# First weight chunk multiplied by halves of a new operand, and the last expert's sums and output transposes taken apart into pieces

## The chip, the cores and the metric

The kernel runs on one NeuronCore of a Trainium2 chip. The metric is the time of one execution on the device, in microseconds (us). Beside the times there is a profile: one execution recorded instruction by instruction, with the clock that TensorE was granted. The engines are named as the profile names them: PE is TensorE (PEld its weight loads), DVE is VectorE, ACT is ScalarE, POOL is GpSimd and SP is SyncE, which here issues DMAs.

## What is computed

The reference is one inference step of a two-layer decoder. 256 prompt tokens and 8 sample tokens go through the same weights, 264 tokens in all. Cut to what matters here:

```python
for l in range(2):
    mod = silu(c) @ w_mod[l] + b_mod[l]                   # shifts, scales and gates sh1, sc1, g1, sh2, sc2, g2
    h = rmsnorm(x, mix_pre_g[l]) * (1 + sc1) + sh1
    z, xbc, dt_raw, u, v, ga, gb = split(h @ w_in[l])
    ya = ssd_branch(z, xbc, dt_raw, ...)                  # Mamba-2 scan, gated group norm
    yb = chunk_mlp_branch(gelu(u), gelu(v), ...)
    merged = sigmoid(ga) * (ya @ w_ssd_out[l]) + sigmoid(gb) * (yb @ w_cmlp_out[l])
    x = x + g1 * rmsnorm(merged @ w_o[l], mix_post_g[l])
    h = rmsnorm(x, ffn_pre_g[l]) * (1 + sc2) + sh2
    f = swiglu(h, ...) if l == 0 else moe_swiglu(h, ...)  # layer 1: top 2 of 8 experts
    x = x + g2 * rmsnorm(f, ffn_post_g[l])
return x (prompt), x (samples), new states
```

Everything is float32.

## The kernel before

**Layout.** Activations lie with the model dimension on the partitions: `x`, `hf` (scratch), `facc` (sum over the experts) are 128 partitions x 8 tiles x 264 tokens. The outputs are wanted with tokens as rows, so at the end `x` is turned by PE through an identity `ident` into PSUM and copied to `xtok`, from which DMAs store it. (The profile names a tile by the first tensor in its memory, so `xtok` stands there as xraw and `yshi` as cst.)

**Products.** A float32 product is made of three faster products of split operands: operand and weight are each cut into a high part and the rest (`xhi`, `xlo`; `whi`, `wlo`), and PE sums whi x xhi, whi x xlo and wlo x xhi in PSUM. A weight matrix comes in chunks of 1024 x 256 (1 MB). SP loads a chunk into `raw`, ACT copies its high part (L350, in layer 1's experts L372), DVE subtracts (L355, L377). `products` (L402) runs one chunk on PE: two output tiles (`outs`, one for the chunk `dt`), eight k tiles each, so 16 matmuls for each of the three products. Where the operand itself is new (`ready` is given), ACT makes `xhi` in two halves of four k tiles (L1313 or L1326) and DVE `xlo` likewise (L1699); PE waits for the half it needs. That happens nine times: for `dt`, `cmlp_out`, `ssd_out` and `w_o` in both layers and for the first gate chunk of layer 0's FFN. In these chunks PE goes through all k tiles of the first output tile against whi, then the second's, then wlo, then whi x xlo, so behind the four matmuls of the first half it waits for the second half.

**Order.** Each engine runs its program in order and meets the others at semaphores (`wait_ge`, `then_inc`). Nothing reorders.

**Layer 1's experts.** If no expert has more than 128 tokens, a branch (`roomy`) takes the tokens of one expert together, runs the expert on them, and scatters the result back by matmuls with `pickT`: DVE and ACT make `yshi` and `yslo` (L1645, L2300), PE multiplies them (`scatter`, L1198) into two PSUM banks `yo`, and DVE adds the banks to `facc` (L2264, `added`). There are four scatter rounds, one for every two tiles, and all use the same two banks, so a round waits for the addition before it. For seven of the eight experts this lies beside the next expert's products. For the last it stands alone.

**The end.** Behind the branch: ACT squares `facc` in halves (L1299), DVE folds the squares of each half from four tiles to two (L1686), PE sums over the partitions with a matrix of ones (`sum_tiles`, L763), ACT takes the root (L1305), DVE the reciprocal (L1694), DVE scales by it and by the gate `g2` and adds to `x` (L1739 to L1746), PE turns 24 blocks of `x` (L1285), DVE copies them (L2319), and POOL stores them with three DMAs (L748, L749). Each step waits for the whole of the one before it, save for the halves.

Of the kernel before, what the change touches and what calls it, by code (L numbers as in the profile page):

```python
# [18 lines left out]
sq_ready sq_folded ssq_ready root_ready h_act h_ready xs_hi xs_lo mod_ready a_exp  # L19
# [12 lines left out]
ys_hi ys_ready scattered scat_added moe_done  # L32
route_arg y_normed merged y_turned y_copied y_out dve_chain""".split()


def hybrid_ssd_chunkmlp_moe_step(nc, A, O):
# [88 lines left out]
    with ctx:  # L125
# [142 lines left out]
        yo = psum[:, 3:5, :]  # L268
        msf = ms[:, :, :].rearrange("p b n -> p (b n)")
# [132 lines left out]
        def products(pe, n, slot, pair, first, last, hi, lo, cols, nk=KT, tiles=MT, ready=None, between=None):  # L402
# [5 lines left out]
            def against_hi(w, first, last, wait=False):  # L408
                for j, out in enumerate(outs):
                    for k in range(nk):  # L410
                        if wait and j == 0 and k % HT == 0:
                            pe.wait_ge(sem["xs_hi"], 2 * ready - 1 + k // HT)
# [4 lines left out]
            def against_lo(last, wait=False):  # L417
                for j, out in enumerate(outs):
                    for k in range(nk):
                        if wait and j == 0 and k % HT == 0:  # L420
                            pe.wait_ge(sem["xs_lo"], 2 * ready - 1 + k // HT)
                        ins = pe.matmul(out, whi[slot][:, k, j * P:(j + 1) * P], lo(k), start=False,  # L422
                                        stop=last and k == nk - 1)
                return ins

            against_hi(whi, first, False, bool(ready))
            if not ready:
                against_lo(False)
# [3 lines left out]
            ins = against_hi(wlo, False, last and not ready)  # L432
            if ready:
                ins = against_lo(last, True)
            ins.then_inc(sem["w_used"], 1)
# [92 lines left out]

        def xs(part):
# [5 lines left out]
        PAIRS = [slice(k, k + MT) for k in range(0, KT, MT)]  # L535

# [16 lines left out]
        def _(sp):  # L553
# [8 lines left out]
            for l in range(L):  # L562
# [77 lines left out]
                with sp.Else():  # L640
# [10 lines left out]
                    behind_first(E - 1, True)  # L651
        @block.gpsimd
        def _(pool):
# [92 lines left out]
            pool.wait_ge(sem["y_copied"], 3)  # L746
            for c in range(NQ):
                pool.dma_start(O["y_p"][0, c * Q:(c + 1) * Q, :], xtok[:, c * D:(c + 1) * D]).then_inc(sem["y_out"], 16)  # L748
            pool.dma_start(O["y_s"][:, 0, :], xtok[0:B, NQ * D:(NQ + 1) * D]).then_inc(sem["y_out"], 16)  # L749
            pool.wait_ge(sem["y_out"], 16 * (NQ + 2))  # L750
# [8 lines left out]
        def _(pe):  # L759
# [5 lines left out]

            def keep_busy(count):
# [4 lines left out]
            def norm(v):  # L771
                if v == 4 * L:
                    for c in range(2):
                        pe.wait_ge(sem["sq_folded"], c + 1)
# [1580 lines left out]
```

## Time and profile before

| | us |
|---|---|
| three timed runs | 1833.31, 1833.51, 1833.87 (median 1833.51) |
| the profiled execution's own time | 1828.2 |
| its span, from the first to the last instruction | 1826.4 |
| PE busy | 1730.2 (95%) |
| DVE busy | 1338.7 (73%) |
| ACT busy | 1047.6 (57%) |
| chain of waits that ended last | PE 83%, DVE 9%, ACT 5% |

The chain of waits follows the program back from its last instruction, at each step to what released it. Its shares say whose work set the end. Busy time is time in which an engine worked at anything, on the chain or not. The granted clock is a share of TensorE's full speed: 1.00 is 2.4 GHz and 0.50 is 1.2 GHz, and these are its only two levels; a value between them is a mean over the stretch.

### The profile page before, as it was taken

Reading aid. Unit: us, or ns where it says so; the run is one execution under the profiler, and the core shown is the slowest. Engines: PE = TensorE matmul, PEld = TensorE weight load, DVE = VectorE, ACT = ScalarE, POOL = GpSimd, SP = SyncE. Lnnn points to the kernel's source line nnn. Section 1 sums busy time; section 2 is a strip of 40 time slices with the busy share of each in tenths; the row PEclk is TensorE's granted clock in tenths of the full one; section 3 lists DMA queues with packets and bytes.
Section 4 is the critical chain, followed back from the end, with each engine's and each line's share of the span. In section 5 each row is a group of like instructions: output and inputs, shape, how many; then the busy total and the mean of one; then the engine's idle time right before and its main releaser. Section 6 shows DMA issues by size and latency. Waiting matters only on the chain.

```text
span 1826.4 us, 33624 instructions
## 1 busy us (share of the span) xinstructions
PE 1730.2 (95%) x13288; PEld 1616.7 (89%) x13288; DVE 1338.7 (73%) x1414; ACT 1047.6 (57%) x1107; POOL 66.8 (4%) x110
## 2 busy tenths in 40 slices
PE   6999997999999999998898999999999999999994
PEld 4888997989999899998788989898999999898993
DVE  3867868554444588967657888788887888788984
ACT  2455744443334446655446767677776777677771
POOL 5001100000000001100010000000000000000000
PEclk8999998999999999999988999999999999999996
DMA  9999742468885357753319999999999999999980
GB/s 283 284 289 326 216 138 73 144 194 281 284 276 167 100 162 226 237 163 116 127 47 290 356 346 353 315 327 352 347 346 302 353 347 354 311 340 352 347 291 25
DMA packets 379499, 465.11 MB, mean 255 GB/s; under 512 B 10403, under 2 KB 351603, under 8 KB 379378
## 3 DMA queue, kind: packets, MB, share of 16 engines
q1 hardware_dynamic: 372370, 441.65, 74.0%
q0 software_dynamic: 6720, 20.86, 3.7%
q8 instruction: 81, 1.33, 0.3%
q10 hardware_dynamic: 304, 1.08, 0.2%
q14 instruction: 24, 0.20, 0.0%
HBM read 452.84 MB, written 10.92 MB: 254 GB/s over the span
## 4 chain that ended last, share of the span: by engine, by line
PE 83%; DVE 9%; ACT 5%; issue 2%; DMA 1%; POOL 0%; SPq 0%; DVEq 0%; ACTq 0%; POOLq 0%
PE psum L413 20%; PE psum L422 10%; PE psum L1224 9%; PE psum L1227 9%; PE psum L1222 9%; PE psum L1246 4%; PE psum L1247 4%; PE psum L1250 4%; PE psum L462 2%; PE psum L763 2%; DVE wlo L355 2%; PE psum L1181 1%; PE psum L1198 1%; ACT whi L350 1%; PE psum L1207 1%
## 5 line engine op out<-in xcount | busy, mean ns | idle before, releaser
L377 DVE TENSOR_TENSOR wlo<-raw,whi 128x2048 fp32r<-128x2048 f32 x219 | 501.7, 2292 | 104.9 <-ACT whi L372 104.0
L372 ACT ACTIVATE whi<-raw 128x2048 fp32r<-128x2048 f32 x219 | 418.3, 1911 | 29.2 <-PE psum L1250 28.1
L355 DVE TENSOR_TENSOR wlo<-raw,whi 128x2048 fp32r<-128x2048 f32 x113 | 258.7, 2290 | 182.0 <-ACT whi L350 182.0
L350 ACT ACTIVATE whi<-raw 128x2048 fp32r<-128x2048 f32 x113 | 216.4, 1915 | 86.5 <-PE psum L413 46.5
L413 PE MATMUL psum<-xhi,whi 128*128 128x264 f32 x1584 | 225.9, 296 | 33.1 <-ACT xhi L1313 21.1
L413 PEld LDWEIGHTS psum<-xhi,whi 128*128 128x128 f32 x1584 | 207.0, 194 | 52.5 <-issue 39.5
L413 PE MATMUL psum<-xhi,wlo 128*128 128x264 f32 x1584 | 215.8, 290 | 0.0
L422 PE MATMUL psum<-xlo,whi 128*128 128x264 f32 x1584 | 208.3, 284 | 0.0
L1222 PE MATMUL psum<-whi,hghi 128*128 128x256 f32 x1408 | 202.2, 286 | 3.8 <-issue 3.0
L413 PEld LDWEIGHTS psum<-xhi,wlo 128*128 128x128 f32 x1584 | 203.2, 192 | 0.0
L422 PEld LDWEIGHTS psum<-xlo,whi 128*128 128x128 f32 x1584 | 199.0, 189 | 0.0
L1224 PE MATMUL psum<-whi,hglo 128*128 128x256 f32 x1408 | 197.1, 282 | 0.0
L1227 PE MATMUL psum<-wlo,hghi 128*128 128x256 f32 x1408 | 196.9, 282 | 0.0
L1222 PEld LDWEIGHTS psum<-whi,hghi 128*128 128x128 f32 x1408 | 179.8, 189 | 5.3 <-issue 4.9
L1227 PEld LDWEIGHTS psum<-wlo,hghi 128*128 128x128 f32 x1408 | 181.0, 191 | 0.0
L1224 PEld LDWEIGHTS psum<-whi,hglo 128*128 128x128 f32 x1408 | 180.9, 191 | 0.0
L1246 PE MATMUL psum<-whi,gthi 128*128 128x512 f32 x352 | 139.5, 396 | 0.0
L1247 PE MATMUL psum<-whi,gtlo 128*128 128x512 f32 x352 | 138.1, 392 | 0.0
L377 DVE TENSOR_TENSOR wlo<-hf,whi 128x2048 fp32r<-128x2048 f32 x44 | 100.9, 2293 | 20.4 <-ACT whi L372 20.3
L1250 PE MATMUL psum<-wlo,gthi 128*128 128x512 f32 x352 | 95.0, 392 | 0.0
L372 ACT ACTIVATE whi<-hf 128x2048 fp32r<-128x2048 f32 x44 | 84.3, 1915 | 12.7 <-PE psum L1250 6.5
L1250 PEld LDWEIGHTS psum<-wlo,gthi 128*128 128x128 f32 x352 | 66.2, 188 | 14.5
(378 smaller groups left out, 1905.1 us busy)
## 6 DMA issues: line engine op xcount, KB each, us to landing
raw<-in_exp_wd_dram SPq DMA_DIRECT2D x76, 1024.0 KB, 5.1
raw<-in_exp_wg_dram SPq DMA_DIRECT2D x72, 1024.0 KB, 6.6
raw<-in_exp_wu_dram SPq DMA_DIRECT2D x72, 1024.0 KB, 6.8
raw<-in_w_in_dram SPq DMA_DIRECT2D x52, 1024.0 KB, 5.4
raw<-in_w_mod_dram SPq DMA_DIRECT2D x17, 1024.0 KB, 5.5
hf<-in_exp_wu_dram SPq DMA_DIRECT2D x16, 1024.0 KB, 6.7
hf<-in_exp_wg_dram SPq DMA_DIRECT2D x16, 1024.0 KB, 6.9
hf<-in_exp_wd_dram SPq DMA_DIRECT2D x12, 1024.0 KB, 5.3
```

The costliest lines, as they stand in the source:

```text
L350: act.activation(whi[slot], raw[slot], ACT.Copy).then_inc(sem["hi_ready"], 1)
L355: dve.tensor_tensor(wlo[slot], raw[slot], whi[slot].bitcast(F32), ALU.subtract) \
L372: act.activation(whi[j % R3], raw6[slot], ACT.Copy).then_inc(sem["hi_ready"], 1)
L377: dve.tensor_tensor(wlo[j % R3], raw6[slot], whi[j % R3].bitcast(F32), ALU.subtract) \
L413: ins = pe.matmul(out, w[slot][:, k, j * P:(j + 1) * P], hi(k), start=first and k == 0, stop=last and k == nk - 1)
L422: ins = pe.matmul(out, whi[slot][:, k, j * P:(j + 1) * P], lo(k), start=False, stop=last and k == nk - 1)
L1222: pe.matmul(out, hghi[:, k, half, :], whi[s][:, k, :], start=k == 0, stop=False)
L1224: pe.matmul(out, hglo[:, k, half, :], whi[s][:, k, :], start=False, stop=False)
L1227: ins = pe.matmul(out, hghi[:, k, half, :], wlo[s][:, k, :], start=False, stop=k == KT - 1)
L1246: pe.matmul(out, gthi[:, f, :], wh[:, cols], start=d == 0 and f == 0, stop=False)
L1247: pe.matmul(out, gtlo[:, f, :], wh[:, cols], start=False, stop=False)
L1250: ins = pe.matmul(out, gthi[:, f, :], wl[:, cols], start=False, stop=f == FT - 1)
```

## The change

There are three parts.

1. `products` gets `in_parts` for the chunks with `ready`: with the first half of `xhi` PE runs whi and wlo against it for both output tiles (16 matmuls, 8 for `dt`), then the same with the second half, then whi x xlo by halves. The wait for `wlo` comes ahead of the second group of matmuls.
2. ACT's load of the table for the square root stands ahead of the gated norm's squares (L1510) instead of behind them.
3. The end moves into the branch, once in each arm. The scatter rounds of the last expert get bank pairs of their own (`last_of`; the fourth uses the first's again). The squares go by pairs of tiles behind each addition, without the fold, and PE sums all eight tiles. `x` is no longer added to on DVE: PE sums it in PSUM, x times `ident` (`turn_x`) plus scaled `facc` times `ident` (`add_turned`), by ordinary matmuls instead of transposes. DVE's scaling by the root's reciprocal and by `g2` is one instruction for each tile and each 128 tokens. ACT and DVE share the copies, and SP stores in place of POOL: the first 128 tokens by themselves, then the others and the samples.

```diff
-            against_hi(whi, first, False, bool(ready))
-            if not ready:
-                against_lo(False)
+            def in_parts():
+                for p, ks in enumerate(x_parts(ready)):
+                    pe.wait_ge(sem["xs_hi"], x_before(ready) + p + 1)
+                    for w in (whi, wlo):
+                        if p == 0 and w is wlo:
+                            pe.wait_ge(sem["lo_ready"], n + 1)
+                        for j, out in enumerate(outs):
+                            for k in range(KT)[ks]:
+                                pe.matmul(out, w[slot][:, k, j * P:(j + 1) * P], hi(k), start=w is whi and k == 0, stop=False)
+                for p, ks in enumerate(x_parts(ready)):
+                    pe.wait_ge(sem["xs_lo"], x_before(ready) + p + 1)
+                    for j, out in enumerate(outs):
+                        for k in range(KT)[ks]:
+                            ins = pe.matmul(out, whi[slot][:, k, j * P:(j + 1) * P], lo(k), start=False, stop=k == KT - 1)
+                return ins
...
+            def out_of(c, k):
+                rows = Q if c < NQ else B
+                return psum[0:rows, 2 * c + k // 4, (k % 4) * P:(k % 4 + 1) * P]
+            def turn_x(c):
+                for k in range(KT):
+                    pe.matmul(out_of(c, k), x[:, k, tokens_of(c)], ident[:, :], start=k % 4 == 0, stop=False)
+            def add_turned(c, half, last):
+                for k in range(KT)[half]:
+                    ins = pe.matmul(out_of(c, k), facc[:, k, tokens_of(c)], ident[:, :], start=False, stop=k % 4 == 3)
+                if last:
+                    ins.then_inc(sem["y_turned"], 1)
+            def outputs():
+                norm(4 * L)
+                pe.wait_ge(sem["scat_added"], ADDED + 3)
+                turn_x(1)
+                for half, ks in enumerate(HALVES):
+                    pe.wait_ge(sem["x_ready"], 8 * L - 4 + half + 1)
+                    add_turned(0, ks, half == 1)
+                pe.wait_ge(sem["scat_added"], ADDED + 4)
+                turn_x(NQ)
+                pe.wait_ge(sem["x_ready"], 8 * L - 4 + 3)
+                add_turned(NQ, slice(0, KT), True)
+                for half, ks in enumerate(HALVES):
+                    pe.wait_ge(sem["x_ready"], 8 * L - 4 + 3 + half + 1)
+                    add_turned(1, ks, half == 1)
...
                         if last:
                             pe.wait_ge(sem["gw_ready"], 2 + e)
+                            turn_x(0)
+                            pe.wait_ge(sem["ys_ready"], 1 + E)
                             for s in range(4):
-                                scatter(s, E)
+                                if s == 3:
+                                    pe.wait_ge(sem["scat_added"], ADDED + 1)
...
+                act.preload_act_table(ACT.Sqrt)
                 for g, ks in enumerate(HALVES):
                     act.wait_ge(sem["samp_done"], G * l + g + 1)
                     act.activation(zs[:, ks, :], hf[:, ks, :], ACT.Square).then_inc(sem["gate_sq"], 1)
-                act.preload_act_table(ACT.Sqrt)
...
+                dve.wait_ge(sem["root_ready"], v)
+                for c, toks in enumerate((slice(0, Q), slice(Q, T))):
+                    then(dve.reciprocal(rs[:, 0, toks], rs[:, 0, toks]))
...
+                    for ks in HALVES:
+                        for t in range(KT)[ks]:
+                            ins = dve.scalar_tensor_tensor(out=src[:, t, toks], in0=src[:, t, toks], scalar=g[:, t, 0:1],
+                                                           in1=rs[:, 0, toks], op0=ALU.mult, op1=ALU.mult)
+                        ins.then_inc(sem["x_ready"], 1)
...
+            sp.wait_ge(sem["y_first"], 1)
+            sp.dma_start(O["y_p"][0, 0:Q, :], xtok[:, 0:D]).then_inc(sem["y_rows_out"], 16)
+            sp.wait_ge(sem["y_copied"], 3)
+            sp.dma_start(O["y_p"][0, Q:S, :], xtok[:, D:2 * D]).then_inc(sem["y_rows_out"], 16)
+            sp.dma_start(O["y_s"][:, 0, :], xtok[0:B, NQ * D:(NQ + 1) * D]).then_inc(sem["y_rows_out"], 16)
```

What stands on PE around the first chunk of `ssd_out` in layer 0, before (zs are the squares of the gated norm, hT the state that is turned behind the chunk):

```order
L763 MATMUL psum<-zs,ones 128x264 x4
L413 MATMUL psum<-xhi,whi 128x264 x16
L413 MATMUL psum<-xhi,wlo 128x264 x16
L422 MATMUL psum<-xlo,whi 128x264 x16
L1070 MATMUL psum<-ident,hT 128x128 x8
```

The first row is 8 matmuls for each output tile, one tile behind the other. In the changed kernel:

```order
L793 MATMUL psum<-zs,ones 128x264 x4
L418 MATMUL psum<-xhi,whi 128x264 x8
L418 MATMUL psum<-xhi,wlo 128x264 x8
L418 MATMUL psum<-xhi,whi 128x264 x8
L418 MATMUL psum<-xhi,wlo 128x264 x8
L423 MATMUL psum<-xlo,whi 128x264 x16
L1138 MATMUL psum<-ident,hT 128x128 x8
```

The matmuls are the same 48; the half of those against wlo that needs only the first half of xhi now stands ahead of the wait for the second half, which comes before the third row instead of inside the first.

The end of DVE's program before, behind its last weight split and the branch (mod holds the gate, rs the reciprocal root):

```order
L1686 TENSOR_TENSOR hf<-hf 128x528 x2
L1694 RECIPROCAL rs<-rs 128x264
L1739 TENSOR_TENSOR facc<-facc,rs 128x1056
L1740 TENSOR_TENSOR facc<-facc,mod 128x4x8
L1743 SCALAR_TENSOR_TENSOR x<-facc,mod,x 128x256 x4
L1746 TENSOR_TENSOR x<-x,facc 128x4x8
L1739 TENSOR_TENSOR facc<-facc,rs 128x1056
L1740 TENSOR_TENSOR facc<-facc,mod 128x4x8
L1743 SCALAR_TENSOR_TENSOR x<-facc,mod,x 128x256 x4
L1746 TENSOR_TENSOR x<-x,facc 128x4x8
L2319 COPY xraw<-psum 128x1024 x2
L2319 COPY xraw<-psum 8x1024
```

Everything up to the copies goes by halves of the tiles and writes x. In the changed kernel:

```order
L1816 RECIPROCAL rs<-rs 128x128
L1824 SCALAR_TENSOR_TENSOR facc<-facc,mod,rs 128x128 x8
L1816 RECIPROCAL rs<-rs 128x136
L1818 TENSOR_TENSOR facc<-facc,rs 128x8x8
L1819 TENSOR_TENSOR facc<-facc,mod 128x8x8
L1824 SCALAR_TENSOR_TENSOR facc<-facc,mod,rs 128x128 x8
L2398 COPY xraw<-psum 8x1024
L2401 COPY xraw<-psum 128x512
```

The folds and the additions to x are gone, the work goes by 128 tokens instead of by halves of the tiles, and three quarters of the prompt's copies went to ACT.

The end of PE's program inside the branch, behind the last scatter product, in the changed kernel (facc, scaled, takes the place of the updated x):

```order
L1347 MATMUL psum<-pickT,yslo 128x264
L793 MATMUL psum<-hf,ones 128x264 x8
L808 MATMUL psum<-ident,x 128x128 x8
L813 MATMUL psum<-ident,facc 128x128 x8
L808 MATMUL psum<-ident,x 8x128 x8
L813 MATMUL psum<-ident,facc 8x128 x8
L813 MATMUL psum<-ident,facc 128x128 x8
```

All of it stands inside the branch. Before, PE had behind the branch:

```order
L1274 UNCONDITIONAL_BRANCH
L763 MATMUL psum<-hf,ones 128x264 x4
L1285 MATMUL psum<-ident,x 128x128 x16
L1285 MATMUL psum<-ident,x 8x128 x8
L125 UNCONDITIONAL_BRANCH
```

The sums grew from four tiles to eight, and 24 transposes became 48 matmuls, of which eight (`turn_x(0)`) stand ahead of the last scatter and 40 behind the sums.

## Rows read from the trace of the kernel before

**Rows 1.** The page: the span.

```profile
span 1826.4 us, 33624 instructions
```

**Rows 2.** Timeline of the end: start, duration, engine, line, output<-input, count, idle before and releaser.

```profile
1789.67 1.28 DVE L2300 SCALAR_TENSOR_TENSOR yslo<-psum,weight,cst 128x1024 fp32r<-128x1024 f32 x1 [5.10 <-ACT cst L1645]
...
1791.06 0.56 PE L1198 MATMUL psum<-pickT,cst 128*128 128x264 f32 x1 [2.57 <-issue]
...
1792.31 0.70 DVE L2264 TENSOR_TENSOR facc<-facc,psum 128x528 f32<-128x528 f32 x1 [1.35 <-PE psum L1198]
...
1798.45 0.70 DVE L2264 TENSOR_TENSOR facc<-facc,psum 128x528 f32<-128x528 f32 x1 [1.34 <-PE psum L1198]
1799.24 2.06 ACT L1299 ACTIVATE hf<-facc 128x1056 f32<-128x1056 f32 x2 [9.60 <-DVEq L2312]
...
1801.12 3.63 PE L763 MATMUL psum<-hf,ones 128*128 128x264 f32 x8 [2.71 <-DVE hf L1686]
...
1804.79 0.48 ACT L1305 ACTIVATE rs<-psum,eps 128x264 f32<-128x264 f32 x1 [2.19 <-PE psum L763]
1805.30 1.80 DVE L1694 RECIPROCAL rs<-rs 128x264 f32<-128x264 f32 x1 [3.27 <-ACT rs L1305]
...
1813.44 5.05 PE L1285 MATMUL psum<-ident,x 128*128 128x128 f32 x24 [8.69 <-DVE x L1746]
...
1817.15 2.59 DVE L2319 COPY xraw<-psum 128x1024 f32<-128x1024 f32 x2 [0.41 <-PE psum L1285]
1820.04 1.11 POOL L748 DMA_DIRECT2D out_y_p_dram<-xraw  x2 [868.02 <-DVE xraw L2319]
```

**Rows 3.** DMA issues of the end: count, size each, median us to landing.

```profile
out_y_p_dram<-xraw POOLq DMA_DIRECT2D x2, 512.0 KB, 3.4
```

**Rows 4.** Busy time by stretch at the end; the third value from the end is PE's clock.

```profile
1788.00:1790.80 2.80, 0.49 (x3) 0.05 (x1) 1.12 (x1) 1.11 (x1) 0.00 (x0) 0.98 0.01 3
1791.00:1799.00 8.00, 4.96 (x16) 3.76 (x16) 2.67 (x4) 0.00 (x0) 0.00 (x0) 0.50 0.01 2
```

**Rows 5.** Timelines elsewhere: operations of the kinds that the new end uses.

```profile
368.01 4.18 PE L769 MATMUL psum<-ident 128*128 128x128 f32 x36
...
372.11 0.64 ACT L1296 ACTIVATE hf<-x 128x528 f32<-128x528 f32 x1 [3.42 <-DVE x L1735]
...
615.29 3.72 PE L763 MATMUL psum<-hf,ones 128*128 128x264 f32 x16
...
833.02 2.16 DVE L2076 SCALAR_TENSOR_TENSOR hf<-xc,spx,psum 128x128 f32<-128x128 f32 x8 [1.21 <-PE psum L939]
```

**Rows 6.** Timelines of first chunks: PE going on with the second half, and one weight split.

```profile
311.27 3.01 PE L413 MATMUL psum<-xhi,whi 128*128 128x264 f32 x12 [2.09 <-ACT xhi L1313]
...
333.58 2.29 DVE L355 TENSOR_TENSOR wlo<-raw,whi 128x2048 fp32r<-128x2048 f32 x1 [0.56 <-ACT whi L350]
...
339.99 3.00 PE L413 MATMUL psum<-xhi,whi 128*128 128x264 f32 x12 [0.65 <-ACT xhi L1313]
...
386.43 1.74 PE L413 MATMUL psum<-xhi,whi 128*128 128x264 f32 x12 [1.32 <-ACT xhi L1326]
...
637.26 1.25 PE L413 MATMUL psum<-xhi,whi 128*128 128x264 f32 x4 [1.31 <-ACT xhi L1326]
```

**Rows 7.** Busy time behind four first chunks, columns as in rows 4.

```profile
311.30:316.00 4.70, 4.70 (x21) 4.70 (x22) 4.67 (x4) 1.72 (x1) 0.00 (x0) 0.50 0.00 0
340.10:343.40 3.30, 3.30 (x15) 3.30 (x16) 2.76 (x2) 1.63 (x1) 0.00 (x0) 0.50 0.10 33
825.00:828.20 3.20, 3.20 (x16) 3.20 (x16) 3.20 (x4) 2.56 (x3) 0.00 (x0) 0.51 0.07 20
875.80:879.10 3.30, 3.30 (x15) 3.30 (x16) 3.27 (x3) 1.64 (x1) 0.00 (x0) 0.50 0.01 2
```

**Rows 8.** Timeline of the gated norm in layer 1.

```profile
865.33 2.32 PE L763 MATMUL psum<-zs,ones 128*128 128x264 f32 x8
865.72 1.28 ACT L1511 ACT_TABLE_LOAD   x1
```

## What the change is predicted to do

> **What bounds the kernel now.** I read the chain of waits first: over nearly all of the program it runs on PE, back to back. A gain can therefore come only where PE idles, where its clock is halved, or at the end, where the chain leaves PE. Then I read the timeline of the end. From PE's last expert product (1791.06 less 2.57 of idle, 1788.49) to the end of the span at 1826.4 the steps stand in single file [rows 1, 2]: the split of the expert's output, four scatter rounds, squares, sums, root, scaling, turns, copies, stores. That is 37.9 us with each engine mostly idle. PE's clock is full just ahead of it and half through the rounds [rows 4]. Last, the timeline of the first chunks: behind four matmuls PE waits for the second half of xhi, 2.09 us for ssd_out, 1.32 for the FFN, 1.31 for dt, 0.65 for w_o [rows 6], and behind some of them it runs a stretch at half clock [rows 7].
>
> **The end, step by step.** All times are on the profiled run's scale.
>
> The turn of x for the first 128 tokens is 8 float32 products. 18 such products took 4.18 us at full clock [rows 5], 0.23 each, so 1.9 us. They fit into PE's 2.57 us ahead of the scatter, which go on until yslo is made (1789.67 + 1.28) [rows 2]: cost nothing. Were that cover gone, they would cost 1.9.
>
> Scatter. Before, a round is 1.25 us of PE (1791.06 to 1792.31, at half clock) and 0.70 of DVE, from the first to the last addition 6.14 apart, done at 1799.15 [rows 2]. With banks of their own PE runs on and DVE is the bound: about 0.75 until the first four products are through at full clock (between 0.6 and the 1.25 of half clock), then four additions of 0.70, done at 1794.6. The new wait, of the fourth round for the first addition, ends at 1792.5, as PE is through with the third.
>
> Squares and sums. ACT squares a pair of tiles in 0.64 [rows 5] right behind its addition; the first is there at 1793.2. PE then sums eight tiles where it summed four. Eight took 3.72 at full clock [rows 5], so 1796.9, where before the sums ended at 1801.12 + 3.63 = 1804.75 [rows 2]. DVE's folds (1.4 us) are traded for 1.8 of PE, which is hidden only in part. This is 7.8 us gained.
>
> Scaling. Root 0.48, then the reciprocal of 128 of 264 columns, 1.80 x 128/264 = 0.87 [rows 2]: 1798.3. A scalar-tensor-tensor on 128x128 takes 2.16/8 = 0.27 [rows 5]; four are done at 1799.4, eight at 1800.5. For the rest DVE needs 0.93 + 0.4 + 2.16 and is done at 1804.0. PE meanwhile: the turn of x for the second 128 tokens, 1796.9 to 1798.8; facc's first half 1799.4 to 1800.3, its second 1800.5 to 1801.4; then 24 products without a wait, 24 x 0.23 = 5.6, to 1807.0. So behind the sums PE, with 40 products of 9.3 us, is the bound, not DVE. Before, scaling and turns ran from 1804.79 to 1818.5 (13.44 + 5.05) [rows 2].
>
> The Trainium skill (FP8 and Floating Point Precision, TensorE Precision Notes) says that true float32 takes four passes through the array. Worked out from it, an estimate: 4 x 128 columns at 2.4 GHz are 0.21, and the end would come 0.7 us sooner; the trace's 0.23 decides.
>
> Copies and stores. ACT and DVE each copy 512 columns, half of 2.59/2 [rows 2], 0.65, with 0.2 for the way out of PE: 1807.8. Before, the last copy ended at 1819.74 and the span 6.66 later [rows 1, 2]. Now the last store is half as large, and SP issues it, whose queue has held nothing since the last weight; the store of the first 128 tokens is long out. No row shows a store from SP. Its bounds are 3.4 us, the landing of one such store [rows 3], and the old 6.66; I take 5.3, since the wait for the program's end stays. End of the span 1813.1, **13.3 us earlier**.
>
> The Trainium skill (DMA: Bandwidth & Descriptors, Latency and other measured facts) gives about 0.6 us to the first byte for a DMA issued on SP and about 1 us for one issued on POOL. By it the end would come 0.4 us sooner still; no row shows it.
>
> **The first chunks.** PE gains what it idles now before the second half, as far as the matmuls pulled ahead fill it: 12 for a chunk of two tiles, 4 for dt. 12 took 1.74 us at full and 3.01 at half clock [rows 6], more than each wait of those chunks; for dt 4 x 0.145 = 0.58 bounds it. Two ssd_out chunks 2 x 2.09, two of w_o 2 x 0.65, the FFN 1.32, two of dt 2 x 0.58; cmlp_out hardly waits. **8.0 us**. The new wait for wlo should cost nothing: the split for w_o's first chunk was done at 333.58 + 2.29 = 335.9, and PE came to the chunk four matmuls before 339.99 less 0.65 [rows 6]; DVE's program has this split ahead of the xlo of the same operand in all nine. Each product with xlo comes sooner after the second half, by what was pulled ahead, yet still 16 matmuls behind it (2 us), which covers one subtraction of half an operand. From these chunks on the program is PE's, so I let the gain pass through; the weight loads are released by splits that move along.
>
> **The clock.** Behind four of these chunks PE ran 4.70, 3.30, 3.20 and 3.30 us at half clock [rows 7]; at full clock that work takes half, so 7.2 us are lost there. With the gap filled PE is busy longer ahead of the fall or comes back sooner. Bounds 0 and 7.2; I take **3.6**, for nothing in the rows says which of the four go.
>
> **The table load.** In layer 1 the sums of the first half are through about 866.4, the table load ends at 867.0 [rows 8]. Ahead of the squares it lies in a long idle time of ACT. Gain between 0 and 0.6, I take **0.4**; nothing for layer 0.
>
> **Sum.** 13.3 + 8.0 + 3.6 + 0.4 = 25.3 us. The profiled execution took 1828.2, the median is 1833.51; taking that difference as the same after, 1833.5 - 25.3 = **1808.2**. Own range: the store at 6.66 and nothing from clock and table make 1813.6; the store at 3.4, all of the clock and 0.6 of the table make 1802.5.
>
> **Rivals.**
> 1. *The first chunks' gains don't pass through* (the change doesn't do what it says there): PE comes sooner, but DVE's and ACT's splits or the loads are next late by as much. For it: DVE is busy without a break behind ssd_out's chunk (4.67 of 4.70) [rows 7]. Against it: PE works without a break there too. Only the end is left: 1833.5 - 13.3 = 1820.2.
> 2. *The end runs at half clock*, if PE's remaining idle time (0.7 us before the scatter, 0.6 before facc) is enough for it to fall as it does now [rows 4]. Eight sums then cost 8 x 3.63/4 = 7.3, from about 1794.8 to 1802.1. 40 products cost at least twice a transpose, 2 x 5.05/24 = 0.42 [rows 2], 16.8 us, and the rest 6.2: 1825.1, a gain of 1.3. With 8.0 + 0.4 the time is 1823.8. Against it: PE idled 2.57 us where the clock fell, and now a quarter of that.
> 3. *Slower: at half clock a product of 128 columns costs what one of 264 columns in the sums costs, 3.63/4 = 0.91* [rows 2], because its weight load sets the pace. Then the 40 products behind the sums take 36.4 and the end comes at 1844.7, 18.3 late; less 8.4 the time is 1843.4. It decides from (1826.4 + 8.4 + 3.7 - 1802.1 - 6.2)/40 = 0.76 us a product, where 0.42 is the nearest row. It needs the clock of rival 2 as well.
>
> **How the numbers follow.** About 0.2% (3.7 us) is what a measurement of this kernel can tell from no change. The forecast gets 0.75, rival 1 0.08, rival 2 0.10, rival 3 0.04; 0.03 is left for a gain that is eaten up to within 0.2%. The range goes from 1801.5, a little under the forecast's own, to 1821, past rival 1, and leaves rivals 2 and 3 out. Faster is the forecast with rivals 1 and 2: 0.93; the same 0.03; slower 0.04.
>
> **What would show it.** In the profile after: additions to facc 0.7 apart behind the last expert; clock 1.00 from the scatter on; 16 records of sums in some 3.7 us; PE without a break behind them; about 17 us from the first scatter product to the last copy, where it was 28.7, and some 5 from there to the end. In the first chunks no idle time before the second half save for dt and ssd_out, and fewer stretches at half clock behind them. The prediction is wrong if the clock is 0.50 at the end, if PE waits for wlo in a first chunk, or if chunks behind a first chunk begin with a new wait as long as the old one.

## The result, and the profile after

The changed kernel takes 1801.84 us in the median of four executions (1799.38 to 1805.66), the kernel before 1833.69 beside it: 0.9824 of it, with a 95% interval of 0.9804 to 0.9845. On the 1833.5 of the prediction that is 1801.2, a gain of 32 us. The sign and the parts were right, the size was not: 25.3 were forecast, and the result lies a hair under the low end of the range (1801.5). A later comparison beside other kernels gave 0.9837 (0.9822 to 0.9852).

The profiled execution has its own time of 1799.38. The first lines of its page (span, granted clock in 40 slices, and the chain by engine):

```profile
span 1797.7 us, 33789 instructions
...
PEclk8999998999999999999988999999999999999999
...
PE 85%; DVE 7%; ACT 5%; issue 2%; DMA 1%; SPq 0%; ACTq 0%; DVEq 0%
```

The span fell from 1826.4 [rows 1] by 28.7 us. PE's last expert product now ends at 1773.16 + 1.10 = 1774.26 where it ended at 1788.49, so 14.2 us came ahead of the end and 14.5 in it. The end, in the timeline of the changed kernel (columns as in [rows 2]):

```profile
1773.16 1.10 PE L1318 MATMUL psum<-wlo,gthi 128*128 128x512 f32 x4
1774.10 1.95 PE L808 MATMUL psum<-ident,x 128*128 128x128 f32 x16
...
1776.78 0.39 PE L1347 MATMUL psum<-pickT,cst 128*128 128x264 f32 x1 [0.74 <-DVE yslo L2380]
...
1777.58 2.55 DVE L2344 TENSOR_TENSOR facc<-facc,psum 128x528 f32<-128x528 f32 x4 [0.85 <-PE psum L1347]
...
1779.11 3.80 PE L793 MATMUL psum<-hf,ones 128*128 128x264 f32 x16
1782.74 1.95 PE L808 MATMUL psum<-ident,x 128*128 128x128 f32 x16
...
1785.64 2.21 PE L813 MATMUL psum<-ident,facc 128*128 128x128 f32 x16 [0.95 <-DVE facc L1824]
...
1789.53 3.89 PE L813 MATMUL psum<-ident,facc 128*8 128x128 f32 x32
...
1793.45 0.69 DVE L2401 COPY xraw<-psum 128x512 f32<-128x512 f32 x1 [0.77 <-PE psum L813]
1794.17 0.36 SPq L683 DMA_DIRECT2D out_y_p_dram<-xraw  x1
1794.58 0.36 SPq L684 DMA_DIRECT2D out_y_s_dram<-xraw  x1
```

The four additions, 6.84 us from the start of the first to the end of the last [rows 2], are one run of 2.55; the turn of x fills PE's wait ahead of the scatter down to 0.74; 16 records of sums take 3.80 (a float32 product stands in the trace as two records). The windows of busy time (columns as in [rows 4]) show the clock, full through the end where it was 0.50, and two first chunks, `ssd_out` of layer 0 and `w_o` behind it:

```profile
308.10:312.20 4.10, 4.09 (x18) 4.10 (x19) 4.06 (x7) 1.92 (x2) 0.00 (x0) 0.50 0.00 0
312.50:316.00 3.50, 3.50 (x31) 3.50 (x31) 3.47 (x4) 0.67 (x1) 0.00 (x0) 1.00 0.00 0
335.70:341.50 5.80, 5.80 (x48) 5.80 (x49) 4.92 (x4) 2.89 (x2) 0.00 (x0) 1.00 0.34 120
...
1776.70:1794.20 17.50, 15.66 (x112) 13.56 (x112) 11.08 (x27) 4.59 (x7) 0.00 (x0) 1.00 0.08 33
```

PE is busy without a break in both chunks; in `ssd_out` the clock falls within the 4.53 us of waiting ahead of the chunk (first row of the next view), and is back before the chunk ends. The first chunks of the changed kernel in its timeline (`ssd_out` of layer 0, FFN, then `dt` of layer 1; they answer to [rows 6]):

```profile
308.11 2.10 PE L418 MATMUL psum<-xhi,whi 128*128 128x264 f32 x8 [4.53 <-ACT xhi L1384]
...
379.00 1.21 PE L418 MATMUL psum<-xhi,whi 128*128 128x264 f32 x8 [1.42 <-ACT xhi L1397]
...
381.06 1.24 PE L418 MATMUL psum<-xhi,whi 128*128 128x264 f32 x8
...
628.36 0.72 PE L418 MATMUL psum<-xhi,whi 128*128 128x264 f32 x4 [1.42 <-ACT xhi L1397]
...
630.41 1.25 PE L418 MATMUL psum<-xhi,whi 128*128 128x264 f32 x4 [0.85 <-ACT xhi L1397]
```

Where a chunk has two output tiles, the second half follows with no idle time; `dt` of layer 1, with one, keeps 0.85 us of its 1.31. From the first matmul of each chunk to the first matmul behind it, in the two traces:

| first chunk | before | after | less by | of it PE's wait |
|---|---|---|---|---|
| dt, layer 0 | 6.14 | 5.66 | 0.48 | 0.79 |
| cmlp_out, layer 0 | 6.40 | 5.96 | 0.44 | 0.15 |
| ssd_out, layer 0 | 10.93 | 7.88 | 3.05 | 2.09 |
| w_o, layer 0 | 8.36 | 5.87 | 2.49 | 0.65 |
| FFN | 7.59 | 6.12 | 1.47 | 1.32 |
| dt, layer 1 | 6.00 | 5.38 | 0.62 | 0.46 |
| cmlp_out, layer 1 | 7.99 | 5.99 | 2.00 | 0.15 |
| ssd_out, layer 1 | 10.42 | 7.67 | 2.75 | 2.20 |
| w_o, layer 1 | 6.80 | 5.90 | 0.90 | 0.66 |
| sum | | | 14.2 | 8.5 |

Of the other 5.7 us, 4.7 are work that ran at half clock: in the nine chunks PE was busy 25.3 us at half clock before and 16.0 after. The last 1.0 no row places. Outside the chunks gains and losses nearly cancel: 2.3 gained at the sums over v of layer 1 and 0.6 in the gated norm, 1.2 lost ahead of 100 us, 1.3 in the scan of layer 1, 0.9 in the routing, all but the gated norm (part 2) places that the change does not touch. So two traces explain 28.7 us. The timed executions differ by 32, and the experiments had to find the other 3.

### The profile page after: what moved, and what is told of

It is laid out like the page before. It is cut to its first block, busy times and chain, and to the rows that moved or that the text cites. A ratio compares the mean times of both kernels' runs of the same rounds, so it can differ in the third digit from the quotient of the medians.

```text
span 1797.7 us, 33789 instructions
## 1 busy us (share of the span) xinstructions
PE 1729.2 (96%) x13368; PEld 1618.9 (90%) x13368; DVE 1333.5 (74%) x1416; ACT 1049.6 (58%) x1111; POOL 64.9 (4%) x107
## 4 chain that ended last, share of the span: by engine, by line
PE 85%; DVE 7%; ACT 5%; issue 2%; DMA 1%; SPq 0%; ACTq 0%; DVEq 0%
PE psum L429 18%; PE psum L1292 9%; PE psum L1295 9%; PE psum L1290 9%; PE psum L436 9%; PE psum L1314 5%; PE psum L1315 4%; PE psum L1318 4%; PE psum L418 2%; PE psum L477 2%; PE psum L793 2%; PE psum L1249 1%; DVE wlo L356 1%; ACT whi L351 1%; PE psum L1275 1%
## 5 line engine op out<-in xcount | busy, mean ns | idle before, releaser
L429 PE MATMUL psum<-xhi,whi 128*128 128x264 f32 x1456 | 199.8, 290 | 0.0
L429 PEld LDWEIGHTS psum<-xhi,whi 128*128 128x128 f32 x1456 | 185.2, 190 | 15.2 <-issue 13.8
L429 PE MATMUL psum<-xhi,wlo 128*128 128x264 f32 x1456 | 194.6, 286 | 0.0
L436 PE MATMUL psum<-xlo,whi 128*128 128x264 f32 x1456 | 190.9, 284 | 0.0
L429 PEld LDWEIGHTS psum<-xhi,wlo 128*128 128x128 f32 x1456 | 182.4, 188 | 0.0
L436 PEld LDWEIGHTS psum<-xlo,whi 128*128 128x128 f32 x1456 | 182.4, 188 | 0.0
L378 DVE TENSOR_TENSOR wlo<-hf,whi 128x2048 fp32r<-128x2048 f32 x44 | 100.9, 2292 | 20.0 <-ACT whi L373 19.9
L1686 ACT ACTIVATE gthi<-psum 128x256 f32 (+1 forms) x88 | 33.9, 385 | 78.4 <-PE psum L1275 78.4
```

Source lines behind the costliest of these rows:

```text
L378: dve.tensor_tensor(wlo[j % R3], raw6[slot], whi[j % R3].bitcast(F32), ALU.subtract) \
L429: ins = pe.matmul(out, w[slot][:, k, j * P:(j + 1) * P], hi(k), start=first and k == 0, stop=last and k == nk - 1)
```

## The experiments

**The parts alone.** E1 is the kernel before with part 1, E2 the changed kernel without parts 1 and 2.

```diff
 E1, on the kernel before
-            against_hi(whi, first, False, bool(ready))
-            if not ready:
-                against_lo(False)
+            if ready:
...
+                in_parts().then_inc(sem["w_used"], 1)
+                return
+            against_hi(whi, first, False)
+            against_lo(False)
...
```

> The kernel before with part 1 of the change alone: the first chunk by halves of its operand, the end and the table load as before. Theory 1 (the first chunks gave what the trace of the changed kernel shows there, 8 to 9 us of PE's waits and 4 to 5 us of work that no longer runs at half clock): 13 to 14 us under the kernel before, about 1819.7 where that takes 1833.5. Theory 2 (only PE's waits came back, and the stretches at half clock fell elsewhere by chance): 8.5 us, about 1825. Rival of the prediction (the gains do not pass through): within 2 us of the kernel before. In layer 1's gated norm the sums and the table load should stand as before (sums 2.3 us, load 1.28 behind the squares) and the first ssd_out chunk start as late behind them as before.

> The changed kernel with the first chunks and the table load put back as before, so only the new end is left. Theory 1 (the parts add up): from the last product of the last expert to the end of the span 23.7 us as in the changed kernel, where it was 37.9; 14.2 us under the kernel before, about 1819.3 where that takes 1833.5. Theory 2 (the end runs at full clock only because the program ahead of it moved): the granted clock falls to 0.5 in the end in some of it and the gain is under 10 us. First chunks as before: PE waits 2.1 us inside ssd_out's, 1.3 inside the FFN's.

E1: 1815.61 us (four executions within 1.2 us) against 1833.98, ratio 0.9895 (0.9878 to 0.9911), a gain of 19 us (16 to 22), more than either theory had. Its turns of the loop over the experts, which get a part of their own below, are as before (1.3 and 1.1 us of waiting, where the kernel before has 1.6 and 1.4). E2: 1820.25, ratio 0.992 (0.9903 to 0.9937), 14.7 us (12 to 18), as theory 1 had it: its end takes 23.5 us and stays at full clock. The parts add up, and rival 1 of the prediction falls. What was too small is the first chunks.

E1 also settles the table load, which it leaves behind the squares. ACT in the gated norm of layer 1 of E1, and PE's sums:

```profile
854.35 1.28 ACT L1525 ACT_TABLE_LOAD   x1
855.58 1.94 PE L777 MATMUL psum<-zs,ones 128*128 128x264 f32 x8
...
856.67 0.48 ACT L1528 ACTIVATE rs<-psum,eps 128x264 f32<-128x264 f32 x1 [1.03 <-PE psum L777]
```

The load is over 1.0 us before the root's input is there, and from the sums to the `ssd_out` chunk E1 takes 6.47 us, as the changed kernel does; the kernel before, in its first trace, took 7.06. Which of the two is late here depends on how PE stands to ACT at that moment. Part 2 has no gain of its own that these runs show.

**Second traces of both kernels.** E5 is the kernel before, E8 the changed one, both unchanged.

> The kernel before, unchanged, to see a second trace of it. The first comparison took 18 to 19 us for the first chunks alone, and the two first traces show only 13 to 14 of it. Theory 1 (the execution that the prediction was made from had fewer stretches at half clock than the usual one): a span near 1832 and a mean granted clock of 0.965 to 0.968, where the first trace has 1826.4 and 0.972, with 3 to 6 more stretches at half clock, most of them behind a first chunk's wait for its second half (ssd_out, w_o, cmlp_out, dt). Theory 2 (the clock's stretches stay where they are, and what differs is transfers in the first 250 us): the same stretches as in the first trace within one, and the time lies ahead of 260 us.

> The changed kernel, unchanged, for a second trace and more executions beside the others. Theory 1 (its executions differ by which of the remaining waits the clock falls behind): 1799 to 1806, mean clock 0.979 to 0.981, the end of 23.7 us at full clock as in the first trace. Theory 2 (its first trace was an unusually good one, as that of the kernel before was): a median over 1804 and a clock under 0.979.

E5: 1831.67 us, span 1829.7, clock 0.969; 10 us more at half clock than in the first trace, in two further stretches and one longer one; one of the two lies in the first chunk of `cmlp_out` of layer 0. The same stretch of the two traces of the same kernel, first E5, then the first trace:

```profile
261.60:264.60 3.00, 3.00 (x14) 3.00 (x15) 3.00 (x4) 2.99 (x3) 0.00 (x0) 0.50 0.39 136
```

```profile
261.60:264.60 3.00, 3.00 (x27) 3.00 (x26) 3.00 (x3) 2.12 (x2) 0.00 (x0) 1.00 0.01 3
```

The chunk took 7.95 us here and 6.40 there; another 1.3 us of the 3.3 between the spans lie ahead of 100 us. That is theory 1 in kind, with fewer stretches and a shorter span than it asked for. So the code alone does not settle behind which waits the clock falls; it differs from execution to execution. Over the 42 executions of the kernel before that stood beside these runs:

| mean clock | executions | mean time, us |
|---|---|---|
| 0.971 and 0.972 | 3 | 1829.5 |
| 0.969 | 5 | 1830.5 |
| 0.968 | 9 | 1832.5 |
| 0.967 | 9 | 1833.2 |
| 0.966 | 9 | 1834.5 |
| 0.965 | 5 | 1836.0 |
| 0.962 and 0.964 | 2 | 1839.4 |

The trace that the prediction was made from has 0.972 and 1828.2: one execution of the 42 was faster. E8, as theory 1 had it: 1802.8, clock 0.978 to 0.981, the end again at full clock. The changed kernel's eight executions lie between 1799.4 and 1805.7, its first trace again the fastest, but only 2.8 under their median.

The eight traces without fillers can be set side by side for the nine first chunks, each summed over the nine. Three have them in the old order (both traces of the kernel before, E2), five in the new one (both of the changed kernel, E1, E3, E4):

| the nine first chunks, us | old order | new order | less by |
|---|---|---|---|
| length, mean (range) | 72.1 (70.6 to 73.4) | 56.4 (56.1 to 57.1) | 15.7 |
| of it PE's waits | 9.3 | 0.9 | 8.4 |
| PE busy at half clock, mean (range) | 28.7 (25.3 to 31.8) | 16.3 (15.1 to 18.1) | 12.4, worth 6.2 |

So the clock gives some 6 us inside the first chunks, and the chunks together 15.7, just under E1's interval of 16 to 22. What E1's 19 have beyond it, 3 to 4 us, these traces do not place.

**The clock by itself.** E6 leaves the order of the kernel before and fills PE's waits with products of the identity.

```diff
+            FILL = {1: 2, 3: 4, 4: 2, 5: 5, 6: 5, 8: 4, 9: 2}
...
                         if wait and j == 0 and k % HT == 0:
+                            if k:
+                                fill(acc[:, 2 * pair + 1, 0:P], FILL.get(ready, 0))
                             pe.wait_ge(sem["xs_hi"], 2 * ready - 1 + k // HT)
```

> The kernel before with filler products (identity times identity, into a PSUM bank that is not yet in use) in PE's waits for the second half of the new operand: 2 for dt of layer 0 and for w_o, 4 for ssd_out, 5 for the FFN and for dt of layer 1, 0.23 us each at full clock. No useful matmul moves, so the waits themselves (8.5 us) stay. Theory 1 (about half of what part 1 gave is work behind these waits that ran at half clock): 4 to 10 us faster than the kernel before, mean clock 0.970 or more where it is 0.967. Theory 2 (the gain is in the matmuls pulled ahead alone): within 2 us of the kernel before.

1827.67 us, ratio 0.9965 (0.9951 to 0.998), 6.4 us faster (4 to 9), clock 0.971 to 0.975: theory 1. Matmuls that compute nothing made the kernel faster, since the useful ones behind them run at full clock: in E6's trace the stretches in the first chunks of `w_o` of layer 0 and `dt` of layer 1 are gone. In the same trace the experts, which it does not touch, take 819.6 us from their first matmul to the start of the last scatter, where the kernel before takes 814.8; if that holds for its timed executions, the clock's share is nearer to 11.

**The waits by themselves.** E9 and E10 hold the clock on both sides. E10 (the same as E7, below) is the changed kernel with fillers in its larger waits; E9 the same with the first chunks in the old order and fillers between the halves too.

```diff
 E9, on E10
+        INSIDE = {1: 2, 3: 8, 4: 2, 5: 5, 6: 5, 8: 8, 9: 2}
...
-                in_parts().then_inc(sem["w_used"], 1)
-                return
...
+            against_hi(whi, first, False, bool(ready))
```

> The kernel of e7 with the first chunks in the order of before the change, and fillers also in the wait for the second half (2 for dt of layer 0 and w_o, 8 for ssd_out, 5 for the FFN and dt of layer 1). The clock should now hold on both sides of the comparison with e7, so what is left between the two is PE's waits alone. Theory 1 (the term of the waits was sized right and the rest of part 1's gain is the clock): 6.5 to 9.5 us slower than e7, mean clock within 0.002 of e7's. Theory 2 (the matmuls pulled ahead save more than the waits that the trace of before shows, for instance in the chunks that follow): 12 us slower or more at the same clock. Rival of the prediction (the gain does not pass through): under 3 us.

> The kernel of e7 again, beside e9 on the same chip: 1791 to 1796, mean clock 0.988 to 0.990.

E10: 1792.49. E9: 1809.76, 17.3 us slower at the same clock (0.989), far past theory 1's 6.5 to 9.5 and within theory 2's 12 or more. But the traces put only part of it into the first chunks: the experts, the same code in both, take 823.6 us in E9 and 813.7 in E10. PE at the turns of the loop over the experts, first E9, then E10:

```profile
1172.34 1.23 PE L1297 MATMUL psum<-whi,hghi 128*128 128x256 f32 x8 [2.88 <-issue]
...
1175.79 0.62 PE L1299 MATMUL psum<-whi,hglo 128*128 128x256 f32 x3 [1.63 <-issue]
...
1384.99 0.62 PE L1299 MATMUL psum<-whi,hglo 128*128 128x256 f32 x3 [2.20 <-issue]
```

```profile
1161.71 1.21 PE L1308 MATMUL psum<-whi,hghi 128*128 128x256 f32 x8 [0.98 <-issue]
...
1366.35 1.22 PE L1308 MATMUL psum<-whi,hghi 128*128 128x256 f32 x8 [0.95 <-issue]
```

"issue" is a wait for which the timeline names no releaser. In E9 PE waits twice at a turn, the second time in the middle of a chunk whose operands are all there. E11 and E12 put four fillers more into a wait of PE, which only moves the code behind them.

```diff
 E11 on E9, E12 on E6
-        BUSY = (18, 22)
+        BUSY = (18, 26)
```

> The kernel of e9 with four more of the fillers that already stand behind each norm's sums (26 for 22, in a wait of PE), which moves all that follows in PE's program. In e9's trace the experts take some 9 us more than in e10's, in waits named issue at the turns of the loop over experts (2.88 and 1.63 us, 3.08 and 2.20) where e10 has 0.98 and 0.95. Theory 1 (those waits hang on where the loop lies in the program, not on the first chunks): the turns come back to 1 to 1.6 us and the time to 1799 to 1803. Theory 2 (they come from the order of the first chunks, through what is queued behind): the turns and the time stay as in e9, 1808 to 1811.

> The kernel of e6 with the same four fillers more behind each norm's sums. In e6's trace the experts took 819.5 us from the first expert's first matmul to the last scatter, in all other traces but e9's 814 to 815. Theory 1 (that hangs on where the loop lies in the program): the experts take 814 to 815 us again, and the kernel is 10 to 12 us faster than the kernel before, about 1821 to 1823. Theory 2 (fillers cost the experts something in any place): 1825 to 1829 as e6, 4 to 8 us faster.

E11: 1802.35 us, 7 us faster than E9 (9.5 by the ratios to the kernel before) for four matmuls more at each of the norms; its waits at the turns are 1.27 and 0.96 and its experts take 813.9. E12: 1840.51, not the 1821 to 1823 of theory 1 but 13 us slower than E6 and slower than the kernel before (ratio 1.0039, 1.0024 to 1.0054). Its profiled execution is the fastest of its eleven; the experts take 827.7 us there, 8 more than in E6's, and the other 5 are in no trace. The turns:

```profile
1178.04 0.38 PE L1230 MATMUL psum<-whi,hghi 128*128 128x256 f32 x1 [2.81 <-issue]
1180.76 1.86 PE L1230 MATMUL psum<-whi,hghi 128*128 128x256 f32 x7 [2.34 <-issue]
...
1389.60 0.38 PE L1230 MATMUL psum<-whi,hghi 128*128 128x256 f32 x1 [2.87 <-issue]
1392.61 1.86 PE L1230 MATMUL psum<-whi,hghi 128*128 128x256 f32 x7 [2.63 <-issue]
```

The same edit took the second wait away in one kernel and brought one of 2.3 and 2.6 us to the other. So these waits go with where the loop lies in PE's program and not with the first chunks; that much is shown.

The traces also show what PE waits for. The pages of the profile list a queue of the kind "instruction", q8. It moves 16 KB at a time, once for some 260 instructions of PE (weight loads counted) where the program runs straight on, so these are PE's own instructions. Ten microseconds around the second turn, from 2.9 us ahead of PE's wait (packets, MB, share of the DMA engines), first E9, then E10:

```profile
q8 instruction: 3, 0.05, 3.1%
```

```profile
q8 instruction: 2, 0.03, 1.4%
```

At each of the 28 turns in the fourteen traces PE's first matmul starts 1.8 to 2.5 us behind the end of the last of these transfers. At the turns of E9 and E12 two of them run side by side, 1.4 to 2.3 us each instead of 1.1, and inside the chunk PE waits for the next one too: it goes on 1.3 to 1.6 us behind its end. By these times PE waits for its own instructions, though no run changed that alone. Why the transfers fall so at one place of the program and not at another stays open. In the kernels before and after the turns are alike (814.8 and 814.3 us of experts in the first traces), so at most half a us of the 28.7 comes from there.

With E11 in E9's place the waits cost 9.9 us by the medians and 8 by the ratios of the two comparisons; E9's 17.3 less the experts' 9.9 are 7.4. The prediction's 8.0 for PE's waits stands.

**The cover ahead of the scatter.** E3 moves the turn of x behind the scatter.

```diff
-                            turn_x(0)
                             pe.wait_ge(sem["ys_ready"], 1 + E)
...
                                 ins.then_inc(sem["scattered"], 1)
+                            turn_x(0)
                             outputs()
```

> The changed kernel with the turn of x for the first 128 tokens moved behind the last scatter, so PE idles about 2.7 us ahead of the scatter as it did before the change. Theory 1 (those 16 records keep PE's clock up, and their place costs nothing): the clock falls to 0.5 behind the idle time, the sums take some 7 us instead of 3.8, and the end grows by 4 to 11 us from 23.7. Theory 2 (the clock would hold anyway, what counts is that PE no longer waits between the rounds): clock 1.00, the end grows by the 1.9 us of the turn alone, to about 25.6.

Its timeline, and a window behind the scatter's start:

```profile
1778.62 0.36 PE L1346 MATMUL psum<-pickT,cst 128*128 128x264 f32 x1 [2.62 <-DVE yslo L2380]
```

```profile
1778.70:1782.00 3.30, 3.30 (x16) 3.30 (x17) 2.00 (x3) 1.29 (x2) 0.00 (x0) 0.53 0.00 0
```

E3 is one execution, of 1805.66 us. The clock falls behind the 2.62 us of idle time, as rival 2 had it, and is full again when the sums start (16 records in 3.73 us); PE's largest wait behind it is 0.95. From the last expert product to the last copy E3 takes 22.9 us where the changed kernel takes 19.9. So 3.0 is the price of the cover: 2.0 for the turn on the path, 1.0 for the scatter at half clock. Neither theory had it whole: the clock does hang on the cover, but a fall costs one stretch and not the end. (Its stores took 5.0 us in this one execution, 3.5 to 3.7 in the seven other traces with SP's stores.)

**The stores.** E4 issues the same three stores from POOL.

```diff
-            sp.dma_start(O["y_p"][0, Q:S, :], xtok[:, D:2 * D]).then_inc(sem["y_rows_out"], 16)
...
+            pool.dma_start(O["y_p"][0, Q:S, :], xtok[:, D:2 * D]).then_inc(sem["y_rows_out"], 16)
...
```

> The changed kernel with the three stores of the end issued by POOL, at the same points and of the same size. From the end of the last copy to the end of the span the changed kernel takes 3.56 us, the kernel before 6.66. Theory 1 (what came sooner is the issuing queue): about 5 us or more, and each issue on POOL takes over 0.5 us. Theory 2 (what came sooner is that only one large store is left behind the last copy): 3.6 to 4.2 us.

```profile
span 1802.6 us, 33789 instructions
...
1795.29 0.69 DVE L2401 COPY xraw<-psum 128x512 f32<-128x512 f32 x1 [0.77 <-PE psum L813]
1796.27 0.55 POOL L777 DMA_DIRECT2D out_y_p_dram<-xraw  x1 [4.67 <-DVE xraw L2401]
1796.82 0.52 POOL L778 DMA_DIRECT2D out_y_s_dram<-xraw  x1
```

E4 is one execution, of 1804.64 us. From the last copy (1795.98) to the end: 6.62 us, against 3.56 with SP and 6.66 before, where two large stores stood there instead of one. Theory 1: the queue decides, the size does nothing. The first issue starts 0.3 us later, the two issues take 0.3 more, and some 2.5 of the 3.1 us come behind them. The Trainium skill (DMA: Bandwidth & Descriptors, Latency and other measured facts) gives about 0.6 us to the first byte from SP's kind of queue and about 1 us from POOL's; the sign agrees, but at the end of a program the difference in these traces is 3.1.

**A faster version.** E7 is the changed kernel with fillers in the remaining waits, and the samples' rows added on DVE.

```diff
+        FILL = {2: 6, 3: 18, 4: 5, 5: 5, 6: 5, 7: 6, 8: 18, 9: 5}
...
+                fill(pe, acc[:, 2 * pair, 0:P], FILL.get(ready, 0))
                 in_parts().then_inc(sem["w_used"], 1)
...
+                fill(pe, acc[:, 2 * (q % 2), 0:P], 15)
                 y_and_state(1)
...
-                turn_x(NQ)
...
```

> The changed kernel with two things more. Filler products of identity by identity in PE's remaining waits: ahead of the first half of the operand (6 for cmlp_out, 18 for ssd_out, 5 for w_o, the FFN and dt of layer 1), ahead of the scan's mix (15), ahead of the sums over v in layer 1 (7) and in the routing (5, 10 and 6). And the 8 samples' rows are added on DVE, so that PE turns them with 8 products instead of 16. Theory 1 (each stretch of 3.4 us at half clock costs 1.7 us): five or more of the seven stretches between 280 and 960 us gone, mean clock 0.985 or more, 6 to 10 us from the clock and 1.8 from the end, about 1791 to 1795 where the changed kernel takes 1802. Theory 2 (a filler that is still running when the operand comes costs what it saves): within 2 us of the changed kernel but for the 1.8 of the end, about 1800.

1792.54 us, ratio 0.9788 (0.9768 to 0.9807), and again 0.9785 as E10: 10 us faster than the changed kernel beside it, clock 0.988 to 0.990, as theory 1 had it. PE in `ssd_out`'s first chunk of layer 0, and the window of the scan ahead of it:

```profile
304.90 4.18 PE L407 MATMUL psum<-ident 128*128 128x128 f32 x36
309.22 1.24 PE L426 MATMUL psum<-xhi,whi 128*128 128x264 f32 x8
...
312.62 1.24 PE L426 MATMUL psum<-xhi,whi 128*128 128x264 f32 x8 [1.20 <-ACT xhi L1402]
```

```profile
287.50:296.00 8.50, 8.16 (x98) 7.35 (x97) 8.18 (x7) 5.22 (x5) 0.00 (x0) 1.00 0.03 4
```

All stretches at half clock between 100 and 930 us are gone; those of the first 100 us and of the routing are left. Here the 18 fillers give little: the chunk takes 7.37 us instead of 7.88, since at full clock PE is through with its 16 matmuls early and waits 1.20 for ACT. The samples gave 1.0 of the 1.8 expected: PE now waits 0.62 for DVE's addition of them.

## Why the prediction was right, and where it was wrong

The steps of the end against the trace, in us behind PE's last expert product:

| | predicted | measured |
|---|---|---|
| last addition to facc | 6.1 | 5.9 |
| sums done | 8.4 | 8.7 |
| last product | 18.5 | 19.2 |
| last copy | 19.3 | 19.9 |
| end of the span | 24.6 | 23.4 |

- **The end, right.** Its mechanism is as forecast: DVE bounds the scatter, PE the rest, the clock is full. The 40 products took 9.73 us of PE with 0.95 of waiting among them, where 9.3 and 0.6 were put down.
- **The store, mis-sized.** 5.3 was taken between 3.4 and 6.66 "since the wait for the program's end stays"; 3.56 was measured. E4 shows that the old 6.66 was POOL's, so the lower bound was the one to take. Product and store together make the end 14.5 instead of 13.3.
- **The first chunks, right.** 8.0 for the waits, 8.5 in the table, 7.4 to 9.9 at a clock held on both sides. The gain passes through, no chunk behind waits anew, and `wlo` cost nothing.
- **The clock, the step that failed.** The mechanism was right and the term too small: 3.6 was taken, with 7.2 as the upper bound, from the four first chunks that ran at half clock [rows 7]. The pair of first traces has 4.7 in the first chunks, the eight traces together 6.2. In the timed executions E1's 19 less 8.5 of waits leave nearly 11 (8 to 14), and E6 gives 6.4 to 11 as a second reading. The bound was none, for two reasons. It was read from one execution, and one with an unusually high clock: in others the clock also falls in `cmlp_out` of layer 0, as E5 shows. And it left out work at half clock in that same trace, such as `dt` of layer 1; all nine chunks have 25.3 us of it, worth 12.6, where the four rows have 14.5:

```profile
637.00:640.40 3.40, 3.14 (x14) 3.14 (x15) 2.59 (x3) 3.29 (x3) 0.00 (x0) 0.50 0.00 0
```

- **"Taking that difference as the same after", wrong too.** Median less profiled execution was 5.3 us before and is 2.5 after, so 2.8 of the 32 us are in the medians and not between the two first traces. Both traces come from about the fastest execution of their kernel; that executions of the changed kernel differ less is not shown (eight of them lie within 6.3 us, seven of the kernel before, beside E1, within 4.9).
- **The table load, nothing.** 0.4 was put down; E1 has the same 6.47 us without it.
- **Rivals.** Rival 1 fell with E1. Rival 2's fall of the clock exists (E3), but the turn of x prevents it, and without it the price is 1 us, not 12: the rival let the clock stay down through the sums. Rival 3 needed that and fell with it. A danger that was not on the list is real: E12 is 13 us slower than E6 for moved code, and 8 of them are in its trace at the turns of a loop.

The sum, put right with what was measured: end 14.5, waits 8.5, and 9 for the clock, which is 32 less the other two and not a measurement of its own; it lies within the readings of 6 to 11. Some 6 of it are shown in the first chunks; that the other 3 are the clock's is argued from E1 and E6 and not placed in a trace.

## What to carry to other kernels

Where PE waits and then runs at half clock, count the work behind the wait too: pulling independent matmuls into the wait gives back both, idle products the second alone. Take the clock's price from several executions, since one trace shows only the falls that it happened to have, and count every stretch at half clock in it. Let SP instead of POOL issue the last store where its queue is idle, and compare the untouched loops of two kernels before believing a difference of some us.

## What the runs showed of the hardware that was not expected

- The mean granted clock of one and the same program varied from 0.962 to 0.972 over 42 executions, and its time with it from 1842.4 to 1827.7 us.
- At the turn of the experts' loop PE waits 0.9 to 1.6 us in eleven traces. In three kernels (E6, E9, E12) it was up to 3.2, in two of them with a second wait of 1.6 to 2.6 in the first chunk, and the experts took 5 to 13 us longer; four matmuls more in front cured E9 and made E6 worse. PE's first matmul follows the end of a transfer of its instructions by 1.8 to 2.5 us at all 28 turns. Why the place in the program decides how these transfers fall is open.
- The end of the program behind POOL's stores took 6.6 to 6.7 us in six traces, whether one or two stores of 512 KB were last; behind SP's it took 3.5 to 3.7 in seven of eight.
